# Latent attention: where VectorE divides a pair's powers, and where ScalarE takes them in its step

### What does this kernel compute?

```python
def mla_mixer(cq, ckv, k_rope, cos, sin, q_norm_g, w_uq, kv_norm_g, w_ukv):
    ...
    def attend(args):
        qn, qp, blk = args
        sc = (jnp.einsum('bqhd,bkhd->bhqk', qn, k_nope, preferred_element_type=jnp.float32)
              + jnp.einsum('bqhr,bkr->bhqk', qp, k_pe, preferred_element_type=jnp.float32))
        qpos = blk * MLA_QBLOCK + jnp.arange(MLA_QBLOCK)
        sc = jnp.where(kpos[None, :] <= qpos[:, None], sc * scale, -jnp.inf)
        pr = jax.nn.softmax(sc, axis=-1)
        return jnp.einsum('bhqk,bkhd->bqhd', pr.astype(v.dtype), v)
```

### What was edited?

VectorE: step 0 divides the pairs 0 and 1 of block 0 instead of pair 0 alone. Each later step n divides pair n+1, as its last work, behind that pair's maximum (or, in step 3, behind the masks); before, step n divided pair n, as its first work. ScalarE: the powers of pair n+1 come first in step n, ahead of the copy of the transposed powers of pair n-1 and the copy of the result of pair n-2; in step 3 they stay last. TensorE's stream is the same.

```diff
@@ ScalarE, mla @@
             if n == 0:
                 scores(*steps[0])
+            if n != 3 and n + 1 < len(steps):
+                scores(*steps[n + 1])
             if 1 <= n <= len(steps):
                 turned(*steps[n - 1])
             if n >= 2:
                 values(*steps[n - 2])
-            if n + 1 < len(steps):
-                scores(*steps[n + 1])
+            if n == 3:
+                scores(*steps[4])
@@ VectorE, mla @@
                 divided(0, 0)
+                divided(0, 1)
             else:
-                if n < len(steps):
-                    divided(*steps[n])
                 for hp in {3: (0, 1, 2), 4: (3,)}.get(n, ()):
                     scores(1, hp)
                     if n == 3 and hp == 0:
                         maxima(1, 0)
-                if n != 3 and n + 1 < len(steps):
-                    maxima(*steps[n + 1])
+                if n + 1 < len(steps):
+                    if n != 3:
+                        maxima(*steps[n + 1])
+                    divided(*steps[n + 1])
```

### What does the profiler show before the change?

The page is one execution under the profiler, slowest core; times in us unless marked ns, Lnnn a source line. Parts: engine busy times, 40 slices in busy tenths (PEclk is TensorE's granted clock), DMA queues, the critical chain, the costliest instruction groups (busy, mean ns, idle before and its releaser), DMA issues.

```text
span 2484.3 us, 46923 instructions
## 1 busy us (share of the span) xinstructions
PE 2405.7 (97%) x20710; PEld 2237.3 (90%) x20710; DVE 1430.6 (58%) x2117; ACT 1250.2 (50%) x1848; POOL 301.8 (12%) x171
## 2 busy tenths in 40 slices
PE   7999999999999999999999999999999999898999
PEld 6999998999899999989999786887789997787999
DVE  6673776665457557766655247643335554576554
ACT  5755655554466375556544367532223444455442
POOL 4214000000141120001000004200000001331000
PEclk9999999999999999999999999999999999999999
DMA  4344444555444353545553336334225542223554
GB/s 175 136 153 165 147 164 170 198 181 191 163 155 152 136 186 127 182 170 202 187 187 121 118 121 219 106 117 148 106 96 180 201 155 102 73 84 136 187 187 170
DMA packets 56059, 382.22 MB, mean 154 GB/s; under 512 B 6064, under 2 KB 9904, under 8 KB 10288
## 3 DMA queue, kind: packets, MB, share of 16 engines
q1 hardware_dynamic: 55104, 375.90, 42.3%
q10 hardware_dynamic: 752, 3.33, 0.4%
HBM read 377.11 MB, written 1.05 MB: 152 GB/s over the span
## 4 chain that ended last, share of the span: by engine, by line
PE 82%; DVE 9%; ACT 4%; DMA 3%; issue 1%; POOL 0%; DVEq 0%; ACTq 0%; POOLq 0%
PE ps L947 21%; PE ps L948 21%; PE ps L949 21%; DVE r L2219 3%; ACT r L1560 2%; PE ps L1028 1%; PE ps L1076 1%; PE ps L1030 1%; PE ps L1029 1%; PE ps L985 1%; PE ps L906 1%; DMA ring<-in_win 1%; PE ps L986 1%; PE ps L987 1%; PE ps L868 1%
## 5 line engine op out<-in xcount | busy, mean ns | idle before, releaser
L947 PE MATMUL ps<-r,r 128*128 128x256 f32 (+1 forms) x4464 | 1326.3, 297 | 5.3 <-DVE r L2276 1.9
L949 PE MATMUL ps<-r,r 128*128 128x256 f32 (+1 forms) x4464 | 1311.1, 294 | 1.0 <-issue 1.0
L948 PE MATMUL ps<-r,r 128*128 128x256 f32 (+1 forms) x4464 | 1312.0, 294 | 0.0
L2219 DVE TENSOR_TENSOR r<-ring,r 128x1024 fp32r<-128x1024 f32 (+2 forms) x558 | 677.7, 1248 | 518.1 <-ACT r L1560 518.0
L947 PEld LDWEIGHTS ps<-r,r 128*128 128x128 f32 x4464 | 842.0, 189 | 41.9 <-issue 9.3
L948 PEld LDWEIGHTS ps<-r,r 128*128 128x128 f32 x4464 | 842.1, 189 | 24.4 <-issue 0.5
L949 PEld LDWEIGHTS ps<-r,r 128*128 128x128 f32 x4464 | 841.7, 189 | 24.9
L1560 ACT ACTIVATE r<-ring 128x1024 fp32r<-128x1024 f32 (+1 forms) x614 | 613.1, 1039 | 287.4 <-DMA ring<-in_fo 68.2
L3145 POOL TENSOR_TENSOR slab<-slab 128x512 f32<-128x512 f32 (+1 forms) x20 | 28.6, 1432 | 1228.8 <-ACT slab L1676 1208.6
L3097 POOL TENSOR_TENSOR r<-ring,r 128x1024 fp32r<-128x1024 f32 x56 | 133.3, 2401 | 231.5 <-ACT r L1560 221.7
L2308 DVE SCALAR_TENSOR_TENSOR slab<-ps,v,slab 128x255 f32<-128x255 f32 (+1 forms) x168 | 67.9, 473 | 78.4 <-ACT slab L1628 78.4
(11 more groups left out here) (342 smaller groups left out, 2571.9 us busy)
## 6 DMA issues: line engine op xcount, KB each, us to landing
ring<-in_win SPq DMA_DIRECT2D x76, 1024.0 KB, 4.7
ring<-in_ada SPq DMA_DIRECT2D x48, 1024.0 KB, 4.8
ring<-in_fi SPq DMA_DIRECT2D x44, 1024.0 KB, 4.7
ring<-in_fo SPq DMA_DIRECT2D x36, 1024.0 KB, 4.7
ring<-in_wup SPq DMA_DIRECT2D x32, 1024.0 KB, 4.7
ring<-in_wdn SPq DMA_DIRECT2D x32, 1024.0 KB, 4.7
ring<-in_hin SPq DMA_DIRECT2D x20, 1024.0 KB, 4.7
ring<-in_nqkv SPq DMA_DIRECT2D x12, 1024.0 KB, 4.8
```

The source lines that it names most:

```text
L947: self.mm(o, hi[:, k - k0, cs], xh, k == 0, False)
L948: self.mm(o, hi[:, k - k0, cs], xl, False, False)
L949: i = self.mm(o, lo[:, k - k0, cs], xh, False, k == last)
L2219: self.tt(K.low(p), K.raw(p), K.high(p).bitcast(F32), ALU.subtract).then_inc(*self.up("w_lo_v", p))
```

### How long did it take before?

| what | value |
|---|---|
| median of 3 runs | 2488.97 us (2486.62 to 2492.17) |
| the profiled execution | 2486.15 us, span 2484.3 us |
| busy share: TensorE, VectorE, ScalarE | 97%, 58%, 50% |
| granted TensorE clock, mean | 0.992 |
| attention steps, first layer | about 386 to 440 us |
| attention steps, second layer | about 1042 to 1096 us |
| TensorE busy, 402 to 440 us | 36.67 us of 38.00, clock 1.00 |
| TensorE busy, 440 to 520 us | 80.00 us of 80.00, clock 1.00 |
| one pair's division, from its reciprocal to the next operation of VectorE (401.83 to 402.42 us) | 0.59 us |
| one pair's powers in block 0, two activations with the reads of their sums (403.07 to 403.85 us) | 0.78 us |
| copy of transposed powers, block 0 (L2005) | 0.36 us |

### Did it help?

Slower: a run takes 0.63% more time than it did.

| kernel | median | runs | ratio to the kernel before |
|---|---|---|---|
| before | 2488.97 us | 3 (2486.62 to 2492.17) | |
| after | 2504.02 us | 3 (2501.80 to 2506.45) | 1.0063, 95% interval 1.0050 to 1.0077 |

A forecast was written before the change was run, and what follows sets the result against it. TensorE was taken to bound the stage; with the division waits gone, delays of 0.8 + 2.3 + 0.8 us (3.9) in the first layer and 3.4 in the second made it 7.3 us later: 2496 us, range 2487 to 2501.

The forecast's parts named there:

- The forecast's first premise: TensorE, busy 36.67 of 38.00 us in the stage and without a gap in the 80 us behind, makes up no delay.
- the waits for the division go away: TensorE's waits for the division vanish, 3.2 us in the first layer and 4.3 in the second; alone worth 7.5 us.
- the value products of step 3 start 0.8 us later: First layer: value products at about 403.65 instead of 402.83 us, their copy standing behind the next pair's powers.
- those of step 5 start 2.3 us later still: Step 5's value products: a table load and two powers, 2.29 us, stand before their copy; about 2.3 us more delay.
- those of step 7 start another 0.8 and 0.3 us later: Step 7's value products: copy held 2.29 us, partly absorbed by ScalarE's slack; estimated 0.8 us first layer, 0.3 second.
- the sum: Delays of steps 3, 5 and 7 added: 3.9 us in the first layer, 3.4 in the second, 7.3 us later.
- The other way out: Copies come in time in the filler's shadow, removed waits count in full: 2481.5 us; faster by over 0.2% given 0.08.

### Why was the prediction wrong in size and right in direction?

**The main cause.** ScalarE works in order. With the powers of the next pair first in its step, the copy of the transposed powers waits behind a maximum that VectorE has not made yet, or behind a table load and two powers. The other stream's work between two steps, the filler, takes about 5.5 us behind steps 1, 3, 5 and 7 and only about 1 us behind steps 2, 4 and 6. Behind the short fillers TensorE needs that copy at once. Its waits for the copy grew from 1.1 to 16.6 us, against 7.4 us of waits for the division that went away, and behind five of the six long ones it then worked at half clock for some 3 us. With ScalarE's old order and VectorE's new one the kernel took 2481.8 us (0.9975 of the kernel before) instead of 2504.0 (1.0063), which shows the cause; ScalarE's new order alone took 2501.4 (1.0052). The Trainium skill (TensorE: Matmul & The Clock Gate, Part 1, "Architectural detail") calls the queues of ScalarE and VectorE strict first in, first out; the trace agrees, with a copy that was held back although its input was ready and its engine idle for 3.35 us.

**The forecast's first premise, that a delay of TensorE's stream is not made up later,** was right: the two attentions grew by 16.4 us in the traces and the whole span by 15.7, and between and behind them nothing was won back (+0.9 and +1.9 us).

**That the waits for the division go away** was right: all four are gone, 7.4 us of them. VectorE's part moves the division into idle time, and alone it is worth 6.5 us (2481.8 against 2488.3 us).

**That the value products of step 3 start 0.8 us later,** since their copy stands behind powers that wait for the maximum, was right: 0.88 and 0.83 us in the two layers, by the distance to the first transposes. (The forecast added 402.48, 0.78 and 0.36 up to 403.65 us; they make 403.62, which changes nothing.)

**That those of step 5 start 2.3 us later still,** since a table load and two powers stand before the copy, was right: 2.39 and 2.40 us.

**That those of step 7 start another 0.8 and 0.3 us later** was an estimate from no row, and somewhat low: 1.09 and 0.71 us. Together the delays by waiting came to 8.3 us, forecast 7.3.

**The step that failed is the sum: it had no term for the clock.** It priced each wait by its length and took the work behind it at the speed of before. The trace of before invited this, since its clock stayed at 1.00 even behind idle stretches of 2.71 and 2.79 us. The new waits of step 3 are 3.5 us, and behind these and most of the others the granted clock fell to about half for some 3 us. That cost 4.73 us in the first layer and 3.36 in the second, 8.1 us, as much as the waiting itself: 8.3 + 8.1 = 16.4. The chip showed it apart from the waiting. With useless products in the waits of the changed kernel, and nothing else altered, the granted clock stayed at 1.00 in both attentions and the time fell from 2503.4 to 2497.6 us on the same chip. That is 8.4 us above the kernel before on that chip (2489.2), about what the waits alone cost. A first measurement of the same kernel gave 9.8 us above it.

**The other way out, that the copies come in time after all and the removed waits count in full, for 2481.5 us,** did not come about with the change; that is the time of the kernel in which the copies keep their place (2481.8 us).

**That VectorE's own waits for the powers cost the time** is ruled out: they are still there, 9.0 us in each attention against 4.4 and 4.5 before, in the kernel with ScalarE's old order, which has the lowest median of all. VectorE had the room for them.

### What carries over to other kernels?

Before an operation is moved to the front of an in-order engine's step, look at what it waits for and at who needs the operations that now stand behind it, and how soon; the same powers at the front cost 0.8 us for each layer in the steps ahead of a filler of about 5.5 us, and 2.4 us in a single step ahead of one of 1 us. Judge a change of two parts part by part: here one part gained 6.5 us, and the other on top of it lost 22 us (2481.8 to 2504.0). Judge the two together as well: the part that gained 6.5 us gained nothing beside the other (2501.4 us without it, 2504.0 with it). When a change opens idle stretches of 1.5 to 3.5 us on TensorE, add a term for the clock behind them, here up to 1.8 us for each.

### What did the runs show of the hardware that had not been expected?

Whether the clock falls behind an idle stretch is not settled by its length. In two profiled executions of the changed kernel (2501.8 and 2495.3 us) it fell behind all four stretches of 3.5 us and both of 2.08, and behind two of the four of 2.44 and one of the two of 1.55, at the same places of the program; before, it stayed at 1.00 behind 2.71 and 2.79 us. With the same wait of 2.44 us in front, the distance from step 5 to step 6 in the first layer was 7.46 us in one execution of the changed kernel and 6.15 us (418.59 to 424.74) in another. What was different before these stretches was not tried. The execution's time goes with it: of six executions of the changed kernel on one chip the fastest, 2495.3 us, had a mean granted clock of 0.991, and the three slowest, 2506.1 to 2507.2 us, had 0.986 or 0.987.

An engine can be given work to gain time: 15 products for each attention that nobody uses, 3.2, 2.3 and 1.5 us of them in the three waits, made the changed kernel 5.8 us faster. It is no remedy here, since the order that has no such waits is another 16 us faster.
